# Decoder step on one Trainium2 chip: a merge group between the scores of the steps without a gate tile, the last two attention gates a step later, merge weights requested at wider intervals

### What does this kernel compute?

```python
p = jnp.einsum('ntd,de->nte', _rms_norm(h, norm_w), w_in)
q, k, v, z_a, b, c, hc, z_b, g_a, g_b = jnp.split(p, _split_points(), axis=-1)
q = _rope(_rms_norm(q.reshape(n, t, N_HEADS, HEAD_DIM), q_norm_w), pos)
k = _rope(_rms_norm(k.reshape(n, t, N_KV_HEADS, HEAD_DIM), k_norm_w), pos)
o_a = attend(q, k, v, sinks)                     # window of 128, blocks of 128 queries, sinks
u_ext = jnp.concatenate([conv_prefix, jnp.where(valid[None, :, None], c * hc, 0)], axis=1)
o_b = b * _causal_conv(u_ext, conv_w)            # depthwise, width 3
br_a = jnp.einsum('nte,ed->ntd', o_a * jax.nn.silu(z_a), w_proj_a)
br_b = jnp.einsum('nte,ed->ntd', o_b * jax.nn.silu(z_b), w_proj_b)
mixed = jax.nn.sigmoid(g_a) * br_a + jax.nn.sigmoid(g_b) * br_b
return h + jnp.einsum('ntd,de->nte', mixed, w_out), k, v, u_ext
```

### Which lines change?

Three edits. In a step without a gate tile the first merge group of the step is put between the two scores (and one more step is walked, so that the gates below have a place). The last two attention outputs are gated four steps after their scores instead of three. The four weight requests that follow an M4 event are put 2, 7, 12 and 17 events behind it instead of 1, 2, 3 and 4; they are issued by GpSimd, each behind its own semaphore wait.

```diff
         if ev[0] == "M4":
             for e in range(4):
-                due.append([1 + e, ("W", 32 + 4 * ev[1] + e + RING)])
+                due.append([2 + 5 * e, ("W", 32 + 4 * ev[1] + e + RING)])
...
-    for i in range(-LEAD, NS + 3):
+    for i in range(-LEAD, NS + 4):
         room += conv_rate if i <= CONV_END else M_RATE
...
         add("S0", i)
         add("FA", i)
+        if fill_of(i) is None and slot:
+
+            merged(slot.pop(0))
         add("S1", i)
         add("FB", i)
         for n, ev in enumerate(slot):
...
                     if f is not None and not late:
                         gate_tile(f)
-                    if 0 <= ev[1] - 3 < NS:
+                    if 0 <= ev[1] - 3 < NS - 2:
                         gate_attention(ev[1] - 3)
+                    elif ev[1] - 4 in (NS - 2, NS - 1):
+                        gate_attention(ev[1] - 4)
                     if late:
                         gate_tile(f)
```

### What did one profiled run look like?

One profiled execution on the slowest core, in us unless ns is written; L12 is line 12 of the kernel. 1 busy time (PEld: TensorE's weight loads), 2 busy tenths in 40 slices (PEclk: granted clock), 3 DMA queues, 4 the chain that ended last, 5 costly groups with the idle time before them and its releaser, 6 DMA issues.

```text
span 811.1 us, 15020 instructions; the slowest of 8 cores (803.4 to 811.1 us)
## 1 busy us (share of the span) xinstructions
PE 750.1 (92%) x4720; PEld 386.2 (48%) x4804; DVE 498.9 (62%) x823; ACT 313.4 (39%) x629; POOL 94.4 (12%) x193
## 2 busy tenths in 40 slices
PE   1789999999899998999999999997799999999998
PEld 1444454454444444456555566664344444444443
DVE  1466577889989999955887676677332233332433
ACT  3556454454444444445555455454111111111000
POOL 2212235010101001100000111111111111100000
PEclk9999999999999999999999999999899999999999
DMA  9847651192627525680323544455553339510983
GB/s 199 211 119 171 110 86 31 33 155 48 107 51 117 83 57 97 92 124 9 53 41 60 72 73 79 73 78 73 95 82 48 50 45 185 117 25 5 338 288 149
DMA packets 72622, 79.66 MB, mean 98 GB/s; under 512 B 47648, under 2 KB 48288, under 8 KB 71904
## 3 DMA queue, kind: packets, MB, share of 16 engines
q0 software_dynamic: 17968, 35.32, 28.8%
q1 hardware_dynamic: 54576, 43.37, 20.7%
HBM read 93.78 MB, written 13.51 MB: 132 GB/s over the span
## 4 chain that ended last, share of the span: by engine, by line
PE 74%; DVE 11%; issue 6%; ACT 4%; DMA 3%; DVEq 1%; POOL 0%; ACTq 0%; SPq 0%; POOLq 0%
PE p_pair L673 26%; PE p_pair L533 20%; PE p_pair L690 7%; PE p_pair L550 7%; PE p_pair L593 6%; PE p_pair L574 2%; DVE s_tCS L1088 2%; PE p_pair L634 2%; DMA s_oT<-s_onb 2%; PE p_pair L623 2%; DVE s_qb L1108 1%; DVE s_qr L1073 1%; DMA s_xbuf<-xin 1%; PE p_pair L510 1%; DVE s_xnb L852 1%
## 5 line engine op out<-in xcount | busy, mean ns | idle before, releaser
L533 PE MATMUL p_pair<-s_xnT,s_ring 128*128 128x512 bf16 (+2 forms) x1243 | 255.6, 356 | 15.0 <-DVE s_gbuf L905 4.2
L533 PEld LDWEIGHTS p_pair<-s_xnT,s_ring 128*128 128x128 bf16 x1280 | 118.1, 101 | 136.7 <-issue 25.1
L673 PE MATMUL p_pair<-s_xnT,s_ring 128*128 128x512 bf16 x494 | 118.1, 379 | 0.9
L550 PE MATMUL p_pair<-s_wqkv,s_xnT 128*128 128x512 bf16 x410 | 97.3, 380 | 0.3
L820 ACT ACTIVATE s_PT<-p_pair 128x1024 bf16<-128x1024 f32 x66 | 67.5, 1023 | 43.1 <-PE p_pair L574 41.6
L673 PEld LDWEIGHTS p_pair<-s_xnT,s_ring 128*128 128x128 bf16 x512 | 49.6, 98 | 56.7
L593 PE MATMUL p_pair<-s_xnT,s_wza 128*128 128x256 bf16 (+1 forms) x576 | 71.0, 269 | 2.0 <-DVE s_za L982 2.0
L1195 POOL DMA_DIRECT2D s_ring<-w_g x64 | 33.9, 538 | 333.6 <-PE p_pair L634 135.3
L673 PE MATMUL p_pair<-s_obT,s_ring 128*128 128x512 bf16 x245 | 61.3, 388 | 6.1 <-DVE s_sga L989 5.5
L996 DVE SCALAR_TENSOR_TENSOR s_sgb<-s_sgb,p_pair 128x512 f32<-128x512 f32 x32 | 21.9, 685 | 69.6 <-PE p_pair L673 69.6
L550 PEld LDWEIGHTS p_pair<-s_wqkv,s_xnT 128*128 128x128 bf16 x416 | 40.4, 98 | 47.5 <-issue 0.5
(11 more groups left out here) (110 smaller groups left out, 868.0 us busy)
## 6 DMA issues: line engine op xcount, KB each, us to landing
s_ring<-w_g POOLq DMA_DIRECT2D x64, 256.0 KB, 5.4
s_xbuf<-xin SPq DMA_DIRECT2D x18, 512.0 KB, 7.1
s_xo<-xin SPq DMA_DIRECT2D x17, 512.0 KB, 8.7
y<-s_xo SPq DMA_DIRECT2D x34, 256.0 KB, 5.2
s_ring<-w_b POOLq DMA_DIRECT2D x32, 256.0 KB, 6.1
s_wqkv<-w_qkv POOLq DMA_DIRECT2D x6, 512.0 KB, 9.5
s_wza<-w_za POOLq DMA_DIRECT2D x8, 256.0 KB, 7.2
s_wo<-w_o POOLq DMA_DIRECT2D x2, 1024.0 KB, 14.4
```

Of the source, the lines that this page charges most:

```text
L533: ins = e.matmul(o, lhsT=ring[ch % RING][:, kk, :], rhs=xnT[:, kk, c0:c0 + width], start=(kk == 0), stop=(kk == 7))
L550: ins = e.matmul(bank(Q_BANK[t % 4]), lhsT=xnT[:, k, ucol(u)], rhs=wqkv[w % 2][:, k, :], start=(k == 0), stop=(k == 7))
L673: ins = e.matmul(merge_bank(*ev), lhsT=ring[ch % RING][:, k, :], rhs=(xnT, qT, xnT, obT)[ty][:, k, c0:c0 + 512], start=(k == 0), stop=(k = ...
```

### How fast was the old version?

| | |
|---|---|
| time, median of 3 runs | 811.46 us (810.63 to 812.77) |
| profiled execution, its own time | 812.14 us |
| span of the profiled execution, slowest core | 811.1 us (cores 803.4 to 811.1) |
| busy: TensorE, VectorE, ScalarE, GpSimd | 750.1, 498.9, 313.4, 94.4 us |
| share of TensorE in the chain that ended last | 74% |

### What was predicted before the run?

TensorE was taken to bound the kernel where the change acts: 11.5 us to gain less 4.1 us given back left 7.4 us of gain, so 804.0 us was expected, between 800.5 and 808.5.

### Did it help?

The kernel now needs 0.86% less time.

| | before | changed |
|---|---|---|
| time, median of 7 runs each | 812.16 us | 805.26 us |
| ratio, with its 95% interval | | 0.9914 [0.9901, 0.9927] |
| profiled execution, its own time | 812.14 us | 805.26 us |
| its span, slowest core (mean of the eight) | 811.1 us (807.2) | 804.1 us (799.9) |

The medians count every execution, the ratios leave out those in which a whole die ran at a lower clock; without these the medians are 804.8 us for the changed kernel, and in the experiments 808.1 us with the merge group between the scores alone and 815.3 us with the wider intervals alone.

A forecast was written before the change was run, and what follows sets the result against it.

The forecast's parts named there:

- The four places to gain, 11.5 us: TensorE, last attention steps: 4.2 us behind the exponential, 5.5 behind a gate, 1.8 of lower clock can go; 11.5 together.
- The clock's share: After the wait for the gate, eight TensorE matmuls take 3.57 us instead of 1.75 at full clock: 1.8 us more.
- The 4.1 us given back: Last attention steps: new waits from moved groups, masks ahead of gates and the late transpose return 4.1 us of the gain.
- The score of step 33: Step 32 has one group, so only a 0.49 us value product precedes the next first score; about 0.9 us comes back.
- The group behind a mask and a gate: A merge group waits for a gate on VectorE that stands behind a mask: about one mask, 1.2 us.
- Steps 34 and 35: Merge groups running closer on VectorE's order, masks first, cost about another 1.2 us over these two steps.
- the 0.8 us left to the late transpose: Gating a step later gives the transposes about two groups, 3.5 us of the 4.34 us wait; about 0.8 us remains.
- The transposes come no sooner than before: Attention-output transposes, for which VectorE waits 4.34 us, stay as late; gating a step later covers 3.5 us.
- The weight requests nearly neutral: GpSimd does little else there and each request waits for a semaphore, so list place hardly matters; no size given.
- The way to a slower time: Groups wait for VectorE about 2 us in each of seven last steps, clock falls twice: some 815 us; slower, chance 0.04.

### Why was the prediction right, and where it was not?

**The main cause.** The change gains 7.6 us, as a mean over the cores, between the first score of step 31 (the first step without a gate tile) and the second group of merge tile 8 (this piece went from 33.3 to 25.7 us), and nothing elsewhere; the time went from 812.16 to 805.26 us. Most of it is one wait: TensorE stood 4.4 to 5.5 us (by core) behind a gate on VectorE, which itself stood behind the gating of an attention output whose transpose was late, and then, on the slowest core, ran about 2.5 us longer at a lower granted clock. The transpose was late because four weight transfers of 256 KB travelled beside it. With these four cut to an eighth of their columns, the rest left out, and the order left alone, the transpose landed in 2.7 us instead of 7.8, the piece took 27.3 us, 6.0 less than before, and the kernel 805.03 us. Both effective parts of the change shorten that wait, each in its own way. The merge group between the scores, alone 808.38 us, lets the requests leave 4.6 to 6.9 us ahead of the transpose instead of 1.8; 1.5 to 3.5 us of the wait were left. The later gates, alone 808.72 us, let TensorE work while it lands; two waits of 0.5 to 0.7 us were left, one of them 2.1 us on one core. The third part, the wider intervals of the weight requests, does nothing in the whole change: the order of GpSimd's requests is the same with it and without it.

**The four places to gain, 11.5 us:** right. They were the second scores of the three steps without a gate tile, which wait for the exponential of the first, and the merge group that waits for the gate, with the lower clock behind it. The waits for the exponential went from 4.2 to 0.3 us, that for the gate from 5.5 to 0.5, and the clock stayed at 1.00. The clock's share was put too low: besides the eight matmuls (3.57 us instead of 1.75) the sample group behind them took 2.55 us instead of 1.89 in the chain before, so it cost 2.5 us rather than 1.8.

**The 4.1 us given back:** new waits that the denser order would bring, forecast as four terms. The sum was right, 3.9 us on the slowest core (3.2 to 3.4 on six others), but by luck: the terms were off both ways. The score of step 33 was to wait 0.9 us and waits 0.3. The group behind a mask and a gate was to wait 1.2 us and waits 1.7 there (1.0 to 1.2 on six of the others). Steps 34 and 35 were to cost another 1.2 us and cost about 1.6: a value product waits 1.10 us for its mask, which VectorE takes only after the normalisation of the step before, and a group 0.46 us for a gate. Another value product waits 0.34 us for a mask, which was not forecast, and the 0.8 us left to the late transpose did not come at all.

**"The transposes come no sooner than before":** this step failed. The prediction took the 4.34 us that VectorE waited for the transpose as given and asked neither why it was late nor what travelled beside it; gating a step later was to cover 3.5 us of them and leave 0.8. The transpose of step 32 took 7.8 us before and 3.6 after, so nothing was left. The same reading made the parts look additive. They are not: alone, the merge group between the scores gains 5.2 us of the piece and the later gates 5.6, but together 7.6. On top of the later gates, filling the three waits of 1.4 us brings 2.0 us of the 4.2 that it takes away; the rest comes back as waits for VectorE.

**The weight requests nearly neutral:** right for this change; the reason given, that each request waits for a semaphore and its place in the list hardly matters, holds only while the order stays. GpSimd sends every request as soon as its semaphore allows, so wider intervals in the list send nothing later unless the order changes. In the whole change the order is the old one. Alone, the wider intervals push one request behind four that wait for later work, and the kernel takes 816.31 us against 812.01.

**The way to a slower time,** groups that wait about 2 us in each of the last seven steps and a clock that falls twice, some 815 us: it did not come. The longest wait in the changed kernel's last steps is 1.7 us. With the merge group between the scores alone the clock did fall twice on the slowest core, behind waits of 1.94 and 2.64 us.

**The time:** 804.0 us was forecast, 805.26 measured, within the range given. The forecast took the gain from the slowest core and passed it on whole; the merge alone (164.04 and 164.03 us) and the output projection bear that out. The slowest core of the profiled execution is another one now, core 0; it lost 3 us against the mean between the first score and step 31 (180.4 us where the mean is 177.3). Its trace shows the same lateness there, at a place that the change does not touch: the transpose of step 13 takes 10.1 us beside four weight loads, VectorE waits for it, and a gate tile waits for VectorE:

```profile
463.24 0.69 DVE L969 TENSOR_TENSOR s_qT<-s_oT,s_za 128x512 bf16<-128x512 bf16 x1 [4.98 <-DMA s_oT<-s_onb]
...
464.87 1.36 PE L596 MATMUL p_pair<-s_xnT,s_wza 128*128 128x256 bf16 x11 [2.22 <-DVE s_za L985]
```

From 460 to 490 us its granted clock is 0.94, against 1.00 on core 1. No run took this wait away, so its share of the 3 us is not shown.

### What carries over to other kernels?

When an engine waits for a small DMA, set its time from issue to landing beside that of its fellows in the same trace: if it is far above their median, look for what travels beside it before its consumer is moved. Two edits that end the same wait do not add up, so run each alone before the gains are summed. In a list walked by an engine that blocks on semaphores, a place in the list is an order and not a time: moving an entry behind one that waits for later work holds it up as long (here one weight request, by some 20 us).

### What did the runs show of the hardware?

A DMA transpose of 128 by 512 bf16 lands in 2.4 us at best and 3.0 in the median (34 transposes of the kernel before, slowest core; the longest took 9.6) and took 7.8 us beside four loads of 256 KB on another queue; beside loads of 32 KB it took 2.7. On all eight cores of the kernel before, the 90 transposes with no weight load in flight landed in 2.4 to 3.1 us, and each of the 24 that took more than 6 us had four weight loads in flight beside it. The transpose of step 32 landed 0.4 to 0.5 us behind the last of its four loads on each of these cores, and 0.5 to 0.7 us behind it in the changed kernel, where the loads had left earlier.

TensorE's clock fell after waits of about 2 us as well: in the kernel with only the scores changed a wait of 1.94 us was followed by eight matmuls in 2.81 us instead of 1.89, and in the one with only the gates changed a wait of 2.14 us by eight in 2.88 us, while in the whole change a wait of 1.69 us was followed by eight in 1.89 us. The length of the wait alone does not decide it: in the kernel with only the wider intervals a wait of 2.00 us was followed by eight matmuls in 2.99 us on one core, and one of 2.46 us by eight in 1.89 us on another.
